# Causal attention with two heads at a time on the array's halves, and probabilities turned by a matmul with a diagonal of their factors

## What was changed

The unit becomes a step of two heads, which take the two halves of the partitions: the scores of one use array rows 0 to 63 and those of the other rows 64 to 127, in two banks. The probabilities are no longer transposed but multiplied with a diagonal matrix of their factors (reciprocal sum, times the gate in the first block), which GpSimd makes for each head and step from the identity. In the combining the values are the stationary operand and the turned probabilities stream; the two heads write partitions 0 to 63 and 64 to 127 of one bank, which gathers all query blocks and, in the first block, all branches, the compressed one included. ScalarE copies that bank to the output, which has features on partitions already. The score with bias is written where the probabilities will lie, five deep. The heads of the first block's output now lie in another order, and the load of the projection's weights follows it. The evictions of the compressed output, the sums on VectorE and the turning at the end are gone.

```diff
-def att_units(branches):
-    return [(b, i, h) for b in range(branches) for pair in ((3, 0), (2, 1)) for h in range(NH) for i in pair]
-def att_plan(m, ctx, n, branches):
+def att_steps(branches):
+    return [(p, br, i) for p in range(NH // 2) for br in range(branches) for i in (3, 0, 2, 1)]
+DEEP = 5
+def att_plan(m, ctx, n, branches, pt=None):
     b = Box()
-    b.sc, b.pr, b.pt = (m.many(ctx, f"{n}_{x}", q, [P, S]) for x, q in (("s", 3), ("p", 4), ("t", 3)))
-    b.st = m.sb(ctx, f"{n}_stat", [P, branches, TT, 2, NH])
-    b.units = att_units(branches)
+    b.steps = att_steps(branches)
+    b.pr = [m.many(ctx, f"{n}_p{side}", DEEP, [P, S]) for side in range(2)]
+    b.diag = [m.many(ctx, f"{n}_d{side}", 3, [P, P]) for side in range(2)]
+    b.pt = pt or [m.many(ctx, f"{n}_t{side}", 2, [P, S]) for side in range(2)]
+    b.st = m.sb(ctx, f"{n}_stat", [P, len(b.steps), 4, 2])
     return b
-def att_pe(pe, m, n, b, q, k, v, ready, mask=None):
-    def score(u):
-        br, i, h = b.units[u]
+def att_ends(b, s):
+    return s + 1 == len(b.steps) or b.steps[s + 1][0] != b.steps[s][0]
+def att_pe(pe, m, n, b, q, k, v, begin=None, mask=None):
+    def score(s):
+        p, br, i = b.steps[s]
         w = (i + 1) * P
-        bank = m.banks.take(pe, n, "score", u, among=(0, 1, 2))
-        for event in ready(br):
-            pe.wait_ge(*event)
         masked = mask and i > 0
-        done = pe.matmul(bank[:, 0:w], q(br, h)[:, i * P:(i + 1) * P], k(br, h)[:, 0:w], stop=not masked)
+        banks = [m.banks.take(pe, n, "score", s, side, among=(0, 1, 2, 3)) for side in range(2)]
+        for side in range(2):
+            done = pe.matmul(banks[side][:, 0:w], q(br, p, side)[:, i * P:(i + 1) * P], k(br, p, side)[:, 0:w],
+                             stop=not masked)
         if masked:
             pe.wait_ge("sel_mask", i)
-            done = pe.matmul(bank[:, 0:w], m.eye_bf[:, :], mask[:, i, 0:w], start=False)
-        done.then_inc("att_score", n, u)
-    def turn(u):
-        br, i, h = b.units[u]
-        p = b.pr[u % 4]
-        bank = m.banks.take(pe, n, "turn", u, among=(3, 4, 5))
-        pe.wait_ge("att_p", n, u)
+            for side in range(2):
+                done = pe.matmul(banks[side][:, 0:w], m.eye_bf[:, :], mask[:, i, 0:w], start=False)
+        done.then_inc("att_score", n, s)
+    def turn(s):
+        p, br, i = b.steps[s]
+        for side in range(2):
+            bank = m.banks.take(pe, n, "turn", s, side, among=(4, 5))
+            pe.wait_ge("att_scaled", n, s)
+            for j in range(i + 1):
+                done = pe.matmul(bank[:, j * P:(j + 1) * P], b.pr[side][s % DEEP][:, j * P:(j + 1) * P],
+                                 b.diag[side][s % 3][:, :])
+            done.then_inc("att_turned", n, s, side)
+    def combine(s):
+        p, br, i = b.steps[s]
+        if s == 0 or b.steps[s - 1][0] != p:
+            bank = m.banks.take(pe, n, "out", p, among=(6, 7))
+            if begin:
+                begin(p, bank)
+        bank = m.banks.of(n, "out", p)
+        for side in range(2):
+            pe.wait_ge("att_pt", n, s, side)
         for j in range(i + 1):
-            done = pe.transpose(bank[:, j * P:(j + 1) * P], p[:, j * P:(j + 1) * P], m.c("ident"))
-        done.then_inc("att_turned", n, u)
-    def combine(u):
-        br, i, h = b.units[u]
-        if h == 0:
-            m.banks.take(pe, n, "out", br, i, among=(6, 7))
-        bank = m.banks.of(n, "out", br, i)
-        pe.wait_ge("att_pt", n, u)
-        for j in range(i + 1):
-            done = pe.matmul(bank[:, h * DH:(h + 1) * DH], b.pt[u % 3][:, j * P:(j + 1) * P], v(br, h, j),
-                             start=(j == 0), stop=(j == i))
-        done.then_inc("att_out", n, u).also("att_out", n, br, i)
-    for u in range(len(b.units) + 4):
-        if u < len(b.units):
-            score(u)
-        if 0 <= u - 3 < len(b.units):
-            turn(u - 3)
-        if 0 <= u - 4 < len(b.units):
-            combine(u - 4)
-def att_act(act, m, n, b):
-    for u in range(len(b.units) + 3):
-        if u < len(b.units):
-            br, i, h = b.units[u]
+            for side in range(2):
+                done = pe.matmul(bank[side * DH:(side + 1) * DH, i * P:(i + 1) * P], v(br, p, side, j),
+                                 b.pt[side][s % 2][:, j * P:(j + 1) * P], start=(j == 0 and not begin),
+                                 stop=(j == i), loose=True)
+        done.then_inc("att_out", n, s)
+    for s in range(len(b.steps) + 4):
+        if s < len(b.steps):
+            score(s)
+        if 0 <= s - 3 < len(b.steps):
+            turn(s - 3)
+        if 0 <= s - 4 < len(b.steps):
+            combine(s - 4)
+def att_turned_out(e, m, n, b, s, side, copy):
+    w = (b.steps[s][2] + 1) * P
+    e.wait_ge("att_turned", n, s, side)
+    if s >= 2:
+        e.wait_ge("att_out", n, s - 2)
+    copy(b.pt[side][s % 2][:, 0:w], m.banks.of(n, "turn", s, side)[:, 0:w]).then_inc("att_pt", n, s, side).also(
+        "bank_free", n, "turn", s, side)
+def att_act(act, m, n, b, oT):
+    for s in range(len(b.steps) + 5):
+        if s < len(b.steps):
+            w = (b.steps[s][2] + 1) * P
+            for side in range(2):
+                x = b.pr[side][s % DEEP][:, 0:w]
+                act.wait_ge("att_s", n, s, side)
+                act.activation(x, x, ACT.Exp, scale=-1.0, bias=b.st[:, s, 0, side:side + 1],
+                               accum_out=b.st[:, s, 1, side:side + 1]).then_inc("att_p", n, s)
+        if 0 <= s - 3 < len(b.steps):
+            att_turned_out(act, m, n, b, s - 3, 1, lambda out, x: act.activation(out, x, ACT.Copy))
+        if 0 <= s - 5 and att_ends(b, s - 5):
+            p = b.steps[s - 5][0]
+            act.wait_ge("att_out", n, s - 5)
+            act.activation(oT[:, p, :], m.banks.of(n, "out", p)[:, :], ACT.Copy).then_inc("oT", n, p).also(
+                "bank_free", n, "out", p)
+def att_dve(dve, m, n, b, big, head):
+    for s in range(len(b.steps) + 3):
+        if s < len(b.steps):
+            p, br, i = b.steps[s]
             w = (i + 1) * P
-            act.wait_ge("att_s", n, u)
-            if u >= 4:
-                act.wait_ge("att_turned", n, u - 4)
-            act.activation(b.pr[u % 4][:, 0:w], b.sc[u % 3][:, 0:w], ACT.Exp, scale=-1.0,
-                           bias=b.st[:, br, i, 0, h:h + 1], accum_out=b.st[:, br, i, 1, h:h + 1]).then_inc(
-                "att_p", n, u).also("att_sums", n, br, i)
-        if 0 <= u - 3 and b.units[u - 3][2] % 2:
-            v = u - 3
-            w = (b.units[v][1] + 1) * P
-            act.wait_ge("att_turned", n, v)
-            if v >= 3:
-                act.wait_ge("att_out", n, v - 3)
-            act.activation(b.pt[v % 3][:, 0:w], m.banks.of(n, "turn", v)[:, 0:w], ACT.Copy).then_inc(
-                "att_pt_act", n, v).also("att_pt", n, v).also("bank_free", n, "turn", v)
-def att_dve(dve, m, n, b, big, end):
-    for u in range(len(b.units) + 4):
-        if u < len(b.units):
-            br, i, h = b.units[u]
-            w = (i + 1) * P
-            bank = m.banks.of(n, "score", u)
-            dve.wait_ge("att_score", n, u)
-            if u >= 3:
-                dve.wait_ge("att_p", n, u - 3)
-            dve.tensor_tensor_reduce(out=b.sc[u % 3][:, 0:w], in0=bank[:, 0:w], in1=reversed_(big[:, h, 0:w]),
-                                     scale=-1.0, scalar=3e38, op0=ALU.add, op1=ALU.min,
-                                     accum_out=b.st[:, br, i, 0, h:h + 1]).then_inc("att_s", n, u).also(
-                "bank_free", n, "score", u)
-        if 0 <= u - 3 < len(b.units) and b.units[u - 3][2] % 2 == 0:
-            v = u - 3
-            w = (b.units[v][1] + 1) * P
-            dve.wait_ge("att_turned", n, v)
-            if v >= 3:
-                dve.wait_ge("att_out", n, v - 3)
-            dve.tensor_copy(b.pt[v % 3][:, 0:w], m.banks.of(n, "turn", v)[:, 0:w]).then_inc(
-                "att_pt_dve", n, v).also("att_pt", n, v).also("bank_free", n, "turn", v)
-        if 0 <= u - 4 and b.units[u - 4][2] == NH - 1:
-            end(*b.units[u - 4][0:2])
-def fm_pe(pe, m, n, o):
-    for f in range(4):
-        bank = m.banks.take(pe, n, "fm", f)
-        for t in range(TT):
-            pe.wait_ge("o", n, t)
-            done = pe.transpose(bank[:, t * P:(t + 1) * P], o[:, t, f * P:(f + 1) * P], m.c("ident"))
-        done.then_inc("o_turned", n, f)
-def fm_act(act, m, n, oT):
-    for f in range(4):
-        act.wait_ge("o_turned", n, f)
-        act.activation(oT[:, f, :], m.banks.of(n, "fm", f)[:, :], ACT.Copy).then_inc("oT", n, f).also(
-            "bank_free", n, "fm", f)
+            for side in range(2):
+                bank = m.banks.of(n, "score", s, side)
+                dve.wait_ge("att_score", n, s)
+                if s >= DEEP:
+                    dve.wait_ge("att_turned", n, s - DEEP, side)
+                dve.tensor_tensor_reduce(out=b.pr[side][s % DEEP][:, 0:w], in0=bank[:, 0:w],
```

(127 more changed lines are left out.)

## What the kernel has to compute

```python
def masked_softmax(s, mask, axis):
    s = jnp.where(mask, s.astype(jnp.float32), NEG_INF)
    e = jnp.exp(s - jnp.max(s, axis=axis, keepdims=True)) * mask
    return e / jnp.maximum(jnp.sum(e, axis=axis, keepdims=True), 1e-30)
...
        sc = jnp.einsum('bqgrd,bkgd->bgrqk', q_b, kw).astype(jnp.float32) + bias
        p = masked_softmax(sc, mask, axis=-1)
        return jnp.einsum('bgrqk,bkgd->bqgrd', p, vw)
...
    gt = jax.nn.sigmoid(gate.reshape(b, s, G, R, 3).astype(jnp.float32))
    o = gt[..., 0:1] * o_cmp + gt[..., 1:2] * o_slc + gt[..., 2:3] * o_win
...
        # second block, keys of the 128 highest index scores alone
        logits = jnp.einsum('bqhd,bqkhd->bhqk', qb, k_sel).astype(jnp.float32) * A_HEAD_DIM ** -0.5
        logits = logits + jnp.transpose(bias, (0, 3, 1, 2)).astype(jnp.float32)
        logits = jnp.where(valid[:, None], logits, -jnp.inf)
        p = jax.nn.softmax(logits, axis=-1).astype(v.dtype)
        return jnp.einsum('bhqk,bqkhd->bqhd', p, v_sel)
```

## Baseline

| what | value |
|---|---|
| time, median of 3 | 2387.62 us (2386.93 to 2393.49) |
| profiled execution: its own time, its span | 2390.3 us, 2388.5 us |
| PE, weight load (PEld) busy | 2106.9 us (88%), 1460.7 us (61%) |
| VectorE (DVE), ScalarE (ACT), GpSimd (POOL) busy | 1101.9, 783.6, 152.5 us |
| mean granted clock of TensorE | 0.864 |
| scores with bias, VectorE, first attention | 64 instructions, mean 491 ns |
| exponentials, ScalarE, first attention | 64 instructions, mean 561 ns, each with 186 ns for reading its sum |
| first attention | units from 172 to 363 us, output turned by 370 us |
| second attention | units from 1612 to 1712 us, output turned by 1717 us |
| turning the whole output, 16 transposes | 3.46 us in each attention |
| compressed output, scaled by VectorE | 16 instructions, mean 282 ns |

### One profiled run, no edit

One profiled execution on the slowest core, in us unless ns is written; L12 is line 12 of the kernel. 1 busy time (PEld: TensorE's weight loads), 2 busy tenths in 40 slices (PEclk: granted clock), 3 DMA queues, 4 the chain that ended last, 5 costly groups with the idle time before them and its releaser, 6 DMA issues. The chain is left out here.

```text
span 2388.5 us, 21704 instructions
## 1 busy us (share of the span) xinstructions
PE 2106.9 (88%) x8478; PEld 1460.7 (61%) x8481; DVE 1101.9 (46%) x1912; ACT 783.6 (33%) x1236; POOL 152.5 (6%) x154
## 2 busy tenths in 40 slices
PE   6979998887878599979999987879998859999995
PEld 3546664566667566758888873336643637777773
DVE  2142222546555233345455432392124357777774
ACT  2142222123131122234344330532224125555562
POOL 0000000112111000001010000000000010000001
PEclk9965558898986799979999998985699879999998
DMA  5410002100000123313323105120020169999994
GB/s 174 130 27 0 0 1 62 27 1 1 1 1 1 45 97 106 124 63 106 106 71 101 59 9 163 46 70 1 1 71 0 50 265 365 412 413 415 412 398 167
DMA packets 122397, 272.30 MB, mean 114 GB/s; under 512 B 22876, under 2 KB 73574, under 8 KB 107192
## 3 DMA queue, kind: packets, MB, share of 16 engines
q1 hardware_dynamic: 105600, 218.71, 25.1%
q0 software_dynamic: 7888, 28.88, 3.3%
q10 hardware_dynamic: 8808, 23.33, 2.5%
HBM read 245.17 MB, written 24.68 MB: 113 GB/s over the span
## 5 line engine op out<-in xcount | busy, mean ns | idle before, releaser
L219 DVE TENSOR_TENSOR cut<-w,cut 128x1024 fp32r<-128x1024 f32 x254 | 308.6, 1233 | 127.6 <-ACT cut L216 127.5
L216 ACT ACTIVATE cut<-w 128x1024 fp32r<-128x1024 f32 x254 | 263.5, 1055 | 193.3 <-PE bank L210 164.6
L210 PE MATMUL bank<-hT,w 128*128 128x512 f32 (+3 forms) x640 | 295.4, 614 | 21.3 <-DMA w<-in_w_in 11.1
L210 PE MATMUL bank<-h_hi,cut 128*128 128x512 f32 x960 | 307.2, 399 | 1.7 <-DVE cut L219 1.7
L210 PE MATMUL bank<-cut,hgT 128*128 128x512 f32 x936 | 231.0, 403 | 0.0
L210 PEld LDWEIGHTS bank<-hT,w 128*128 128x128 f32 (+3 forms) x640 | 118.2, 190 | 172.2 <-issue 161.6
L210 PEld LDWEIGHTS bank<-h_hi,cut 128*128 128x128 f32 x960 | 181.4, 189 | 46.5 <-DVE cut L219 2.2
L210 PEld LDWEIGHTS bank<-cut,hgT 128*128 128x128 f32 x936 | 175.4, 191 | 39.8
L210 PE MATMUL bank<-h_lo,cut 128*128 128x512 f32 x480 | 189.8, 396 | 0.0
L210 PE MATMUL bank<-w 128*128 128x128 f32 x1088 | 147.8, 296 | 36.1 <-ACT w L216 23.2
L210 PEld LDWEIGHTS bank<-w 128*128 128x128 f32 x1088 | 138.5, 208 | 55.1 <-ACT w L216 38.7
(11 more groups left out here) (413 smaller groups left out, 2953.5 us busy)
## 6 DMA issues: line engine op xcount, KB each, us to landing
w<-in_w_exp_gate SPq DMA_DIRECT2D x39, 1024.0 KB, 8.9
w<-in_w_exp_up SPq DMA_DIRECT2D x39, 1024.0 KB, 11.4
wd<-in_w_exp_down SPq DMA_DIRECT2D x39, 1024.0 KB, 12.9
w<-in_w_up SPq DMA_DIRECT2D x22, 1024.0 KB, 7.7
slot_out<-n_h ACTq DMA_DIRECT2D x39, 512.0 KB, 8.3
w<-in_w_in SPq DMA_DIRECT2D x5, 2048.0 KB, 9.0
w<-in_w_in SPq DMA_DIRECT2D x9, 1024.0 KB, 8.0
w<-in_w_out SPq DMA_DIRECT2D x4, 2048.0 KB, 7.8
```

The lines of the kernel that those rows point to most:

```text
L210: return Done(self, self.e and self.e.matmul(out, lhsT, rhs, start=start, stop=stop, skip_group_check=loose))
L216: return Done(self, self.e and self.e.activation(out, in_, func, **kw))
L219: return Done(self, self.e and self.e.tensor_tensor(out, x, y, op))
```

## A guess before measuring

TensorE was taken to bound both attentions. 48 steps at 3.0 us are 144 us against 284, with 15 us from the ends about 2235 us; some steps at the low clock make 2245 us, range 2205 to 2325.

## On the chip

The kernel now needs 6.6% less time.

The kernel after takes 2232.83 us (median of 4, 2228.73 to 2234.53) against 2390.55 us before in the same comparison, a ratio of 0.9342 with a 95% interval of 0.9319 to 0.9366. One execution of before in that comparison took 4053.27 us: it is counted in the 2390.55, without it the median of the other three is 2387.62 us, and it is no part of the ratio. So the change gives 155 to 158 us; between the two profiled executions it is 157.7 us of span.

The account below looks back on a forecast made before the run.

Parts of the forecast that it names:

- TensorE bounds the attentions: Both attentions before: TensorE busy for all of 50 us at clock 0.50, VectorE and ScalarE idle for two thirds.
- Halves work side by side: Attention steps: scores on two row halves fall from 2.13 to 1.07 us, combining on two column halves from 2.24 to 1.07.
- The clock rises because the mix is now mostly full-array products: Attentions: mostly full-array 128x128 products, which run at 2.4 GHz elsewhere at 127 ns each, so TensorE needs 2.4 us a step.
- A step takes 3.0 us at the high clock: 2.4 of TensorE's work and the rest waits: Attention step of two heads: TensorE 2.4 us, VectorE and ScalarE about 2, GpSimd in the chain, with waits 3.0 us.
- The ends give 15 us: Attention ends: the closing turn (3.46 us each) and the compressed output's evictions go, another 15 us.
- 140 us for the steps: Both attentions: 48 steps at 3.0 us are 144 us against 284 before.
- 10 off for steps at the low clock: Attentions: some steps at the low clock move the forecast from about 2235 us to a likeliest 2245 us.
- Slower, if the clock stays low and halves don't overlap: Attentions at 1.2 GHz: a step costs 6.4 + 0.4 us against 5.9, giving 2416 us; chance of slower 0.05.

Follow-up runs that it names:

- The swap alone: Kernel before with only the combining's operands swapped (values stationary, probabilities streaming), transposes and single heads kept, no halves side by side: 2369.30 us, ratio 0.9912.
- none of the three: Kernel after with transposes for the diagonal products, the old combining, and both heads' scores in one row half: 2368.86 us, ratio 0.9899.

## Review

### Why the prediction was right

The kernel after took 2232.8 us against 2390.6 us before; the forecast was 2245 us, 2205 to 2325. The size was right, and the reason given for the clock, on which most of the size rests, was wrong.

**The main cause.** TensorE bounds both attentions, and its clock there went from 1.2 to 2.4 GHz (granted clock 0.50 and 0.50 over the two before, 0.96 and 0.91 after). Putting the scores of two heads on the array's two row halves is enough to bring that about, in the new order of two heads at a time. With the products replaced by transposes and the combining put back, so that the row halves were the only one left of the three changes to TensorE's work, the kernel took 2220.6 us with a granted clock of 0.95 over the first attention and 0.91 over the second; with the row halves taken away as well it took 2368.9 us with 0.51 and 0.54. The two attentions take 139.8 us in the one and 283.4 us in the other. Of these 148 us the overlap itself is the smaller part: at the high clock the scores of two heads at 384 columns took 1.49 us in one half and 0.85 us in two, by width some 0.53 us for the mean step, so 26 us in 48 steps as an estimate, and the other 120 or so are the clock. In the kernel after the row halves are not the only way to the high clock: taken away there, products and swap staying, they cost 39.8 us and no more.

**TensorE bounds the attentions (right).** Before it was busy for all of 50 us at a clock of 0.50; after it is busy for all of 40 us at 1.00, with VectorE and ScalarE busy for 49% and 56%.

**Halves work side by side (right).** This was read from the compressed branch, where 64 instructions took 8.07 us over two halves and 4.12 us over four quarters. In the kernel after, putting both heads of the scores in one row half raised 0.85 to 1.49 us at 384 columns, and putting both heads of the combining in one column half raised 1.03 to 1.89 us; the kernel took 2272.7 and 2255.5 us, against 2232.8. That tiles of the array can load weights and multiply in parallel is what the Trainium skill says ("TensorEngine Tiling (Array Packing)", Key Properties), and these runs agree for float32.

**The clock rises because the mix is now mostly full-array products (wrong as the reason).** This is the step that failed, though the number held. The forecast saw that full-array products ran at 2.4 GHz elsewhere and took the products with the diagonal for what would bring the clock up. In the kernel before, products put in place of the transposes and nothing else left the clock at 0.50 and took 2440.3 us, 52 us more. In the kernel after, transposes put in place of the products left it at 1.00 and took 2208.1 us, 24.8 us less. So the products are neither enough in the old order of work nor needed in the new. The clock did rise, for another reason, and that the number came out is luck in this step. Had the change been these products alone, the same argument would have forecast a gain and met a loss. What is left of the argument: with neither the scores nor the combining on two halves, products and swapped combining together still brought the clock to 1.00. Whether the products were needed in that kernel is open, since the swap with transposes, two heads at a time and no halves, was not run.

**No one part is necessary (not foreseen).** Without the row halves the clock rose as well, if later, where products and swap were both there: with the scores in one half the first attention was at 0.52 to about 200 us and at 1.00 from there on, and with neither scores nor combining on two halves the kernel took 2294.2 us at 0.90 and 0.89. The swap alone, in the kernel before, raised it in the second attention and not in the first, 2369.3 us. The busy share of the profile doesn't tell which level TensorE gets: it is 100% in stretches at 0.50 and in stretches at 1.00. The Trainium skill says that the gate goes by how busy the array has been of late ("TensorE: Matmul & The Clock Gate", What's actually happening). With the profile's busy share for "busy", these rows don't agree with it. What sets the level, these runs don't show.

**A step takes 3.0 us at the high clock: 2.4 of TensorE's work and the rest waits (near, by two errors that cancel).** The eight steps from 210.37 to 233.38 us take 2.88 us each, and TensorE has no idle time in them. So its work was put too low, and the waits that the forecast allowed for are not there, though GpSimd with 0.2 us and two times 0.6 us a step is now in the chain.

**The ends give 15 us (near).** Forecast were 140 us for the steps and 15 for the ends (the turning of the whole output and the evictions of the compressed one), with 10 off for steps at the low clock. From TensorE's last combining to the next stage it was 6.8 and 5.1 us before and is 0.7 us in both attentions after, and the compressed branch is 1.6 us shorter: 12 us, of which some 4 go back into the steps, where the compressed output is now made in four pieces of 1.0 us. The whole stages gave 158.6 us, the time ahead of the first score 4 us, and 5.4 us were lost between the attentions, which wasn't forecast. Of these, the wait for the first projection's weights, whose load is now in smaller pieces, grew from 16.3 to 18.5 us; the rest wasn't traced.

**Slower, if the clock stays low and halves don't overlap (didn't happen).** The nearest run, none of the three changes but all the rest, took 2368.9 us: even then the pairing and the shorter ends gain 25 us.

### What to carry to other kernels

A stage in which TensorE is busy all the time at a granted clock of 0.50 may have up to twice its speed left; both attentions here had. Look for small products that can share the array, two 64-row products in different row halves and different banks, one right behind the other: here that alone was worth 148 us of 2369, most of it through the clock. Another bank for each and this order are what was run; that they are needed was not tested. Before arguing that some instruction raises the clock, put that instruction alone into the old kernel; here it took 52 us more and raised nothing. And take a part out of the new kernel as well as putting it into the old: here either of two ways was enough for the clock, and only the kernel with none of the three parts showed how much hung on one of them. Once the clock is high, count instructions again: the product with a diagonal, which saves a scaling on VectorE, costs 24.8 us against a transpose. The kernel with transposes left that scaling out, so what it would cost on an engine that is half idle is still to be measured.

### What the runs showed of the hardware

- TensorE busy for 160 us on end at a granted clock of 0.50 (the swap alone, first attention), and for 50 us on end at 1.00 in the second attention of the same execution.
- The parts nearly add up at the high clock: products add 25.8 us with the old combining (2220.6 to 2246.4) and 24.8 with the new (2208.1 to 2232.8); the swap with column halves takes off 12.5 us with transposes (2220.6 to 2208.1) and 13.6 with products (2246.4 to 2232.8). The runs are from different chips, on which before differed by up to 5.7 us, so the two smaller numbers are rough.
- GpSimd takes 0.6 us to scale a 128x128 float32 identity by a column, the mean of 64 in the first attention of the kernel after (0.60 us with none of the three parts, at the low clock of TensorE):

```profile
L223 POOL TENSOR_SCALAR nsa_d<-consts,nsa_stat 128x128 f32<-128x128 f32 x64 | 38.0, 605 | 3.1
```
